# Stick-breaking projections moved from the projection stage into the dilated attention

**Profile.** The page is one execution under the profiler, slowest core; times in us unless marked ns, Lnnn a source line. Parts: engine busy times, 40 slices in busy tenths (PEclk is TensorE's granted clock), DMA queues, the critical chain, the costliest instruction groups (busy, mean ns, idle before and its releaser), DMA issues.

```text
span 2695.8 us, 46622 instructions; the slowest of 8 cores (2669.8 to 2695.8 us)
## 1 busy us (share of the span) xinstructions
PE 2365.1 (88%) x13168; PEld 985.6 (37%) x13168; DVE 1957.3 (73%) x2870; ACT 1926.9 (71%) x2689; POOL 289.1 (11%) x307
## 2 busy tenths in 40 slices
PE   1899899787872778999989988999999999999999
PEld 0344444444440233333333333333333333333443
DVE  0866754566775877898788888888888888887522
ACT  1444332688773777979978988898899889899352
POOL 2534332000003000000000000000000000000010
PEclk9999999666675788999999999999999999999999
DMA  8222221411005368635732654364356356446473
GB/s 150 81 89 88 79 79 49 134 48 48 17 15 150 108 137 176 126 117 136 135 102 96 130 126 90 103 129 124 98 121 118 100 146 124 102 101 114 128 141 86
DMA packets 140277, 285.75 MB, mean 106 GB/s; under 512 B 32384, under 2 KB 71424, under 8 KB 140032
## 3 DMA queue, kind: packets, MB, share of 16 engines
q0 software_dynamic: 34432, 104.35, 23.8%
q1 hardware_dynamic: 105600, 178.43, 20.7%
HBM read 328.34 MB, written 58.72 MB: 144 GB/s over the span
## 4 chain that ended last, share of the span: by engine, by line
PE 64%; issue 9%; DVE 8%; ACT 8%; DMA 5%; POOL 4%; POOLq 2%; DVEq 0%; SPq 0%; ACTq 0%; another core or an unknown queue 0%
PE pb L962 19%; PE pb L976 11%; PE pb L887 5%; PE pb L916 5%; PE pb L300 4%; PE pb L902 4%; PE pb L900 4%; PE pb L940 3%; POOL t L456 3%; PE pb L622 2%; ACT P L652 2%; PE pb L281 2%; PE pb L606 2%; POOLq L150 2%; PE pb L609 2%
## 5 line engine op out<-in xcount | busy, mean ns | idle before, releaser
L962 PE MATMUL pb<-h2T,ring 128*128 128x512 bf16 x2816 | 678.6, 382 | 12.4 <-DMA ring<-wgu 6.8
L1009 ACT ACTIVATE E<-pb 128x1024 bf16<-128x1024 f32 (+1 forms) x576 | 562.1, 976 | 129.8 <-PE pb L887 89.4
L962 PEld LDWEIGHTS pb<-h2T,ring 128*128 128x128 bf16 x2816 | 252.4, 98 | 355.2 <-issue 96.6
L1124 DVE TENSOR_TENSOR E<-E,X 128x2048 bf16<-128x2048 bf16 x256 | 312.6, 1221 | 57.2 <-ACT X L1020 55.4
L976 PE MATMUL pb<-Wd,actT 128*128 128x512 bf16 x1408 | 337.5, 384 | 6.8 <-DVE actT L1171 6.8
L1020 ACT ACTIVATE X<-pb 128x1024 bf16<-128x1024 f32 (+1 forms) x288 | 281.4, 977 | 85.1 <-PE pb L902 79.3
L1243 POOL DMA_DIRECT2D ring<-wgu x176 | 93.3, 530 | 2025.7 <-PE pb L962 1679.9
L1014 ACT ACTIVATE sp<-sp 128x1024 bf16<-128x1024 bf16 (+1 forms) x288 | 291.0, 1014 | 10.2 <-DVE sp L1114 9.5
L887 PE MATMUL pb<-q,kv 64*128 64x512 bf16 (+1 forms) x1152 | 225.2, 386 | 68.8 <-DMA q<-qs 35.3
L1087 DVE TENSOR_SCALAR E<-E 128x2048 bf16<-128x2048 bf16 (+1 forms) x288 | 191.9, 666 | 68.0 <-ACT E L1009 67.5
L1114 DVE TENSOR_TENSOR sp<-E 128x1024 bf16<-128x1024 bf16 (+1 forms) x288 | 190.2, 660 | 47.1 <-DVE E L1107 34.7
(11 more groups left out here) (94 smaller groups left out, 3230.9 us busy)
## 6 DMA issues: line engine op xcount, KB each, us to landing
ring<-wgu POOLq DMA_DIRECT2D x176, 512.0 KB, 6.1
kv<-kv SPq DMA_DIRECT2D x144, 256.0 KB, 3.2
xs<-x SPq DMA_DIRECT2D x32, 512.0 KB, 3.7
xr<-x SPq DMA_DIRECT2D x32, 512.0 KB, 4.1
x<-xr SPq DMA_DIRECT2D x32, 512.0 KB, 2.9
xy<-x SPq DMA_DIRECT2D x32, 512.0 KB, 3.5
out<-xy SPq DMA_DIRECT2D x32, 512.0 KB, 2.8
V<-vdil SPq DMA_DIRECT2D x8, 1024.0 KB, 6.5
```

What stands on the lines that cost most here:

```text
L962: m = e.matmul(K.banks[MIX.bank[(kind, n)]], lhsT=K.ring[n % 3][:, c, sl(1 if up else 0, 128)], rhs=K.h2T[t % 2][:, c, :], start=(c == 0), ...
L1009: e.activation(out=K.E[i % 4][:, par, :, seen(i)], in_=K.pb[0][:].rearrange("p (h t) -> p h t", h=2)[:, :, seen(i)], func=AF.Exp).then_inc ...
L1124: a = e.tensor_tensor(out=ei[:].rearrange("p r h t -> p r (h t)"), in0=ei[:].rearrange("p r h t -> p r (h t)"), in1=K.X[n % 2][:].rearrang ...
```

**Starting point.**

| what | value |
|---|---|
| time, median of 3 runs | 2697.64 us (2696.77 to 2698.85) |
| profiled execution, its own time | 2697.41 us |
| its span on the slowest core (core 5) | 2695.8 us |
| spans of the eight cores | 2669.8 to 2695.8 us |
| busy over the span | TensorE 88%, VectorE 73%, ScalarE 71%, GpSimd 11% |
| TensorE's first matmul | about 50 us |
| last projection work, first dilated work | about 485 us |
| last dilated work | 810 us |
| 480 to 490 us: TensorE busy, DMA share | 7.4 us, 0.95 |

**Reference program.**

```python
h = _rmsnorm(x, attn_norm_w[l])
proj = jnp.einsum('bsd,de->bse', h, w_in[l])          # 1024 -> 3072
qa, ka, va = proj[..., 0:512], proj[..., 512:1024], proj[..., 1024:1536]
qs, ksb, vs = proj[..., 1536:2048], proj[..., 2048:2560], proj[..., 2560:3072]
qa = _apply_rope(_rmsnorm(heads(qa, 8), q_norm_w[l]), cos, sin)
ka = _apply_rope(_rmsnorm(heads(ka, 8), k_norm_w[l]), cos, sin)
# 8 heads: (window, dilation) = (128,1), (512,4), (2048,16), merged by softmax denominators
o_dil = _dilated_attention(qa, ka, heads(va, 8))
# 8 heads: sigmoid breaks, strictly causal
o_sb = _stick_breaking(heads(qs, 8), heads(ksb, 8), heads(vs, 8))
mixed = concat(_rmsnorm(merge(o_dil), ...), _rmsnorm(merge(o_sb), ...))
x = x + mixed @ w_out[l]
h = _rmsnorm(x, ffn_norm_w[l])
x = x + (silu(h @ w_gate[l]) * (h @ w_up[l])) @ w_down[l]
```

**Modification.**

- The projections for the stick-breaking heads (96 products of 8 matmuls each) leave the projection stage. That stage now writes its normed, transposed activations (`hT`) to DRAM, and the dilated stage reads them back and does the projections between its units. They use one PSUM bank.
- The dilated sums use three tiles of one bank (256 queries each) instead of two tiles of two banks (512 queries); the piece that crosses into the next tile is a step of its own (`PX`).
- The values of the dilated heads have one buffer for each dilation instead of two.
- In the projection stage the streams of ScalarE and VectorE are split more finely, the copy into `qkT` moves from VectorE to ScalarE, and some tiles have three or four buffers instead of two or three. The identity matrix is made first, and three of six weight loads are issued later.
- The first loads of the mix and the scaling of the output weights are done in the last quarter of the dilated stage.

```diff
+def pool_ident(e, K):
+    e.memset(K.ident[:], 1.0).then_inc(K.s_fill, 1)
+    e.wait_ge(K.s_fill, 1)
+    e.affine_select(out=K.ident[:], in_=K.ident[:], pattern=[[-1, 128]], base=0, channel_multiplier=1,
+                    compare_op=ALU.is_equal, fill=0.0).then_inc(K.s_fill, 1)
+    e.wait_ge(K.s_fill, 2)
+    e.drain().then_inc(K.s_ident, 1)
...
 def proj_streams():
     nt, qt, qk, vs = ([] for _ in range(4))
...
     for b in range(NB):
         G = b // 4
-        xl.append((("xl", b), 6.0, [("hn", b - 3)]))
...
-        a_norm.append((("hc", b), 1.02, [("nt", b), ("vs", 16 * (G - 1) - 1), ("qk", 4 * (G - 1) - 1)]))
+        a_h.append((("hc", b), 1.02, [("nt", b), ("vs", 4 * (G - 1) - 1), ("qk", 4 * (G - 1) - 1), ("ho", G - 2)]))
         for part in range(2):
             qk.append((("qk", b, part), 1.8, [("hc", b)]))
-        a_qk.append((("qsq", b), 1.02, [("qk", b), ("rot", b - 2)]))
-        d_qk.append((("qsum", b), 1.15, [("qsq", b)]))
+        a_qsq.append((("qsq", b), 1.02, [("qk", b), ("rot", b - 3)]))
+        d_sum.append((("qsum", b), 1.2, [("qsq", b)]))
         a_qk.append((("ql", b), 0.22, [("qsum", b)]))
         a_qk.append((("qr", b), 0.22, [("ql", b)]))
         d_qk.append((("qn", b), 1.25, [("qr", b), ("t2", b - 2), ("cos", b - 2)]))
         if b % 4 == 0:
             rl.append((("rl", G), 2.5, [("tab", G - 2)]))
...
         qt.append((("qt", b), 0.6, [("rot", b)]))
-        d_out.append((("qtc", b), 0.7, [("qt", b)]))
-
-        vs.append((("vs", 16 * G + b % 4), 1.8, [("hc", b)]))
-        a_out.append((("vc", b), 0.6, [("vs", 16 * G + b % 4), ("vo", b - 2)]))
+        a_t.append((("qtc", b), 1.02, [("qt", b)]))
+        vs.append((("vs", b), 1.8, [("hc", b)]))
+        a_v.append((("vc", b), 0.6, [("vs", b), ("vo", b - 2)]))
         vo.append((("vo", b), 2.5, [("vc", b)]))
         if b % 4 == 3:
-            for kind, n in SBP:
-                m = 16 * G + 4 + (n if kind == "kq" else 8 + n)
-                vs.append((("vs", m), 1.8, [("hc", b)]))
-                needs = [("vs", m), ("ko", 8 * G + n - 4) if kind == "kq" else ("so", G - 2)]
-                if n % 2 == 0:
-                    a_out.append((("oa", m), 0.6, needs))
-                else:
-                    d_out.append((("od", m), 0.7, needs))
-                if kind == "kq":
-                    ko.append((("ko", 8 * G + n), 2.5, [("oa" if n % 2 == 0 else "od", m)]))
-            so.append((("so", G), 4.0, [("oa", 16 * G + 14), ("od", 16 * G + 15)]))
-    return {"PE": [nt, qt, qk, vs], "ACT": [a_norm, a_qk, a_out], "DVE": [d_norm, d_qk, d_out], "POOL": [rope, rot],
-            "SP": [xl, rl, vo, ko, so]}
-
...
 def pool_proj(e, K):
-    for j in range(6):
-        e.dma_start(out=K.W[j][:], in_=K.win_d[:, sl(j, 512)].rearrange("(c p) e -> p c e", p=128)).then_inc(K.s_w[j], 16)
+    def weights(j):
+        w = K.W[j] if j < 3 else K.Wsb[j - 3]
+        e.dma_start(out=w[:], in_=K.win_d[:, sl(j, 512)].rearrange("(c p) e -> p c e", p=128)).then_inc(K.s_w[j], 16)
+
+    pool_ident(e, K)
+    for j in range(3):
+        weights(j)
     pool_consts(e, K)
     e.wait_ge(K.s_wCS, 1)
...
+            if 2 <= n < 5:
+                weights(n + 1)
...
 def sp_proj(e, K):
...
+            e.wait_ge(K.s_hc, 4 * n + 4)
+            e.dma_start(out=K.h_d[n], in_=K.hT[n % 2][:]).then_inc(K.s_ho[n % 2], 16)
...
+UNITS = [dict(p=p, r=r, c=c, kb=kb, last=kb + 2 == NB // r)
+         for p in range(4) for r in (16, 4, 1) for c in range(r) for kb in range(0, NB // r, 2)]
+CPS = [u for u, a in enumerate(UNITS) if a["r"] == 16]
+ADS = [u for u, a in enumerate(UNITS) if a["r"] != 16]
+FINAL = [u for u, a in enumerate(UNITS) if a["r"] == 1 and a["kb"] % 4 == 2]
+CROSS = [u for u, a in enumerate(UNITS) if not a["last"]]
+PAIR_UNITS = len(UNITS) // 4
 
 def unit_width(u):
     return 384 if UNITS[u]["last"] else 512
 
+def freed_by(u):
+
+    if u < 0:
+        return ("cp", -1)
+    return ("cp", CPS.index(u)) if UNITS[u]["r"] == 16 else ("ad", ADS.index(u))
+
+def through(u):
+
+    if u < 0 or UNITS[u]["last"]:
+        return ("PV", u)
+    return ("PX", CROSS.index(u))
+
+def last_of(p, k):
+
+    return max((u for u, a in enumerate(UNITS) if a["p"] == p and a["r"] == (16, 4, 1)[k]), default=-1)
+
 def dil_streams():
...
+        p = a["p"]
+        S.append((("S", u), 0.3, [("ex", u - 2)]))
+        ex.append((("ex", u), 0.08 + 0.9 * f, [("S", u), through(u - 4)]))
         mk.append((("mk", u), 0.05 + 0.64 * f, [("ex", u)]))
-        crosses = a["kb"] % 4 == 2 and not a["last"]
-        PV.append((("PV", u), 0.75, [("mk", u), ("vl", 3 * a["p"] + k), freed_by(a["g"] + crosses - 2)]))
...
         if a["r"] == 16:
...
+            a_ev.append((("cp", CPS.index(u)), 0.7, [("PV", u), ("om", 8 * p - 1)]))
+        else:
+            d_ev.append((("ad", ADS.index(u)), 0.95, [("PV", u), ("cp", 16 * p + 15)]))
+            if u in FINAL:
+                n = FINAL.index(u)
+                a_rec.append((("dl", n), 0.6, [("ad", ADS.index(u)), ("om", n - 2)]))
+                a_rec.append((("de", n), 0.6, [("dl", n)]))
+                d_div.append((("om", n), 0.7, [("de", n), ("od", n - 2)]))
+                od.append((("od", n), 2.5, [("om", n)]))
+    for G in range(8):
+        hl.append((("hl", G), 6.0, [("vs", 12 * (G - 1) - 1)]))
+        for n in range(12):
+            m = 12 * G + n
+            vs.append((("vs", m), 1.8, [("hl", G)]))
+            needs = [("vs", m), ("ko", 8 * G + n - 4) if n < 8 else ("so", G - 2)]
+            if n % 2 == 0:
+                a_out.append((("oa", m // 2), 0.6, needs))
+            else:
+                d_out.append((("od_", m // 2), 0.7, needs))
+            if n < 8:
+                ko.append((("ko", 8 * G + n), 2.5, [("oa" if n % 2 == 0 else "od_", m // 2)]))
+        so.append((("so", G), 4.0, [("oa", 6 * G + 5), ("od_", 6 * G + 5)]))
+
+    early = [("S", 3 * PAIR_UNITS - 1), ("ko", 63), ("so", 7)]
+    pf.append((("pf", 0), 4.0, early))
+    for c in range(8):
+        pf.append((("pf", 1 + c), 6.0, early[:1] + [("ws", c - 2)]))
+        ws.append((("ws", c), 3.1, [("pf", 1 + c)]))
+    ring.append((("rg", 0), 2.0, early[:1]))
+    return {"PE": [PV, S, vs], "ACT": [a_ev, a_rec, a_out, ex], "DVE": [d_ev, d_div, d_out, mk], "POOL": [ring, ws],
+            "SP": [vl, od, hl, ko, so, pf]}
+
+DIL = Turns(dil_streams(), {"S": {7: None}},
+            {"vs": ("S", lambda m: ("oa" if m % 2 == 0 else "od_", m // 2))})
 
 def pe_dil(e, K):
-    started = set()
-
-    def sums_free(g):
-        kind, n = freed_by(g)
+    def sums_free(u):
+        kind, n = freed_by(u)
         if n >= 0:
             e.wait_ge(K.s_cp if kind == "cp" else K.s_ad, n + 1)
 
+    def add(u, b, at, n, tile, to, fresh):
+
+        a = UNITS[u]
+        w = K.V[(16, 4, 1).index(a["r"])][:, b, a["c"], :] if a["r"] > 1 else K.V[2][:, b, :]
+        t = K.banks[4 + tile % 3]
+        for h in range(2):
+            e.matmul(t[sl(h, 64), to:to + n], lhsT=w[:, sl(h, 64)], rhs=K.P[u % 4][:, h, at:at + n], start=fresh, stop=True,
+                     skip_group_check=True)
+        for h in range(2):
+            m = e.matmul(t[sl(h, 64), 256 + to:256 + to + n], lhsT=K.ones[:], rhs=K.P[u % 4][:, h, at:at + n], start=False,
+                         stop=True, skip_group_check=True)
+        return m
+
     def products(u):
         a = UNITS[u]
...
-        pieces = []
-        base = c % 2 * 256 if r == 16 else kb % 4 * 128
-        pieces.append((kb, 0, 256, a["g"], base))
-        if a["last"]:
-            pieces.append((kb + 1, 256, 128, a["g"], base + 128))
-        elif kb % 4 == 0:
-            pieces.append((kb + 1, 256, 256, a["g"], base + 128))
-        else:
-            pieces.append((kb + 1, 256, 128, a["g"], base + 128))
-            pieces.append((kb + 1, 384, 128, a["g"] + 1, 0))
-        for b, at, n, g, to in pieces:
-            fresh = g not in started
-            if fresh:
-                started.add(g)
-                sums_free(g - 2)
-            w = v[:, b, c, :] if r > 1 else v[:, b, :]
-            t = K.pb[2 + g % 2]
-            for h in range(2):
-                e.matmul(t[sl(h, 64), to:to + n], lhsT=w[:, sl(h, 64)], rhs=pt[:, h, at:at + n], start=fresh, stop=True,
-                         skip_group_check=True)
-            for h in range(2):
-                m = e.matmul(t[sl(h, 64), 512 + to:512 + to + n], lhsT=K.ones[:], rhs=pt[:, h, at:at + n], start=fresh,
-                             stop=True, skip_group_check=True)
-        m.then_inc(K.s_pv, 1)
+        e.wait_ge(K.s_v[k], 16 * (a["p"] + 1))
+        if a["kb"] == 0:
+            sums_free(u - 3)
+        add(u, a["kb"], 0, 256, u, 0, a["kb"] == 0)
+        add(u, a["kb"] + 1, 256, 128, u, 128, False).then_inc(K.s_pv, 1)
+
+    def cross(i):
+        u = CROSS[i]
+        sums_free(u - 2)
+        add(u, UNITS[u]["kb"] + 1, 384, 128, u + 1, 0, True).then_inc(K.s_px, 1)
 
     def scores(u):
         a = UNITS[u]
```

(240 more changed lines are left out.)

222 lines of the change are left out of this document (88 added, 134 removed).

**Outcome.** The edit saved 3.5% of the run time.

The change makes the kernel faster: 2603.28 us (median, 2598.29 to 2603.68) against 2697.20 us, a ratio of 0.9648 with a 95% interval of 0.9631 to 0.9665. The forecast was 2,553 us, range 2,500 to 2,640. In some executions the cores of one die run at a lower granted clock and take longer; the times here leave these out, and the rows are of cores that kept their clock.

The account below looks back on a forecast made before the run. The prediction took TensorE to bound the projection stage, then VectorE, and TensorE the mix, left alone; 2,698 - 185 (projection stage) + 65 (dilated stage) - 25 (into the mix) = 2,553 us, range 2,500 to 2,640.

Parts of the forecast that it names:

- The projection stage: Projection stage: half its matmuls leave, VectorE limits next at about 255 us with waits, stage ends near 300 us, 185 us less.
- the start: Head of the projection stage: TensorE, idle the first 50 us while weights load, starts near 30 with half coming later.
- The clock: Dilated stage: denser TensorE work raises the granted clock from 0.67, shrinking its 260 us of old work toward 190.
- The dilated stage: Dilated stage with the moved projections: 370 us of TensorE work, taken as 390 us against 325, 65 us more.
- Into the mix: Passage from dilated stage to mix, 810 to 835 us: loads and output-weight scaling come earlier, 25 us less.
- The strongest way to the other side: Dilated stage: clock stays at 0.5, stage takes 700 instead of 325 us, kernel ends near 2,860; slower was given 0.04.

**Why the prediction was right in direction and 50 us too hopeful.**

The forecast was 2,553 us: 185 us less in the projection stage, 65 more in the dilated stage and 25 less on the way into the mix. Measured were 2,603 us.

**The main cause.** The kernel is 94 us faster because 768 matmuls of 128x512, half of those in the projection stage, left a stage that TensorE limited (it was busy 180 of 200 us) and went to a stage where they cost little. The projection stage became 183 us shorter; 25 us of that are what making the identity matrix first, alone, brought in the kernel before; the rest belongs to the matmuls together with the finer streams and added buffers, which no run separated. The dilated stage became 88 us longer. Of its growth only 34 us belong to 672 of the 768 matmuls, 168 us of work at 0.25 us each: with seven of the eight matmuls of each projection left out, the stage took 388 instead of 422 us, at a granted clock of 0.70 instead of 0.95. The denser work raises the clock from mostly the lower level of 1.2 GHz to nearly always 2.4 GHz, which gives back 79 to 89 us, mostly on the old work, and it fills 45 to 54 us in which TensorE was idle (the bounds come from two cores, one of which lacks some 50 matmul records). Those 134 us are more than the whole gain. The clock was 0.64 to 0.70 in the three versions of the stage where TensorE is busy 74 to 78% of the time, and 0.95 where it is busy 89%. The Trainium skill ("TensorE: Matmul & The Clock Gate", Part 1: The HAM clock gate) says that this gate has just two levels and is set by how busy TensorE has lately been; these traces agree.

**The projection stage, forecast 185 us shorter: it became 182.8 us shorter, in part by luck.** The forecast let TensorE start at 30 us, then took 255 us for VectorE as the next limit at 6.6 us a block, and rounded 285 up to 300. The stage ended at 293.6. TensorE's first transposes came at 13.0 and its first projection at 22.2 us, and from there the stage took 271 us, so an earlier start and a longer run made up for each other. VectorE's own work was as forecast, 219.5 us or 6.9 a block. From 50 to 293 us it is busy 203 of 243 us (84%) and TensorE 79%; VectorE is the busiest, but the chain through it, ScalarE and GpSimd leaves it idle a sixth of the time, and no run tested which of them limits. The step that failed here is the start, taken for an effect of half the weights coming later: with all six loads back at the start the stage ended 2 us later (5 in the median of the cores). In the kernel before, TensorE had waited 54.9 us for GpSimd's signal that the identity matrix was made, which stood behind the weight loads. Making the identity first, alone, in the kernel before, brought the dilated stage 24.7 us forward and the kernel from 2,697 to about 2,670 us.

**The clock, forecast to rise and to shrink 260 us of old work to 190: right.** With no projections in the stage at all the old work kept TensorE busy 270 us at 0.64. With them, 385 us less 768 matmuls at 0.25 us leaves 193 us for it, an estimate. Forecast were 370 us of busy TensorE in all; measured are 375 on the slowest core and 385 where nearly all matmuls are recorded.

**The dilated stage, forecast 65 us longer: too small, it grew by 87.7.** The failed step is the 390 us taken for the whole stage over 370 us of TensorE work. TensorE's work was up to 15 us more, and the 20 us left for idle time were 38 to 47. Some 10 us of the idle time is a wait for the activations, whose load stands in the DMA queue behind the values at the head of the stage. And the smaller sums were counted as work of VectorE that fits beside the rest, while with no projections in it at all the stage took 363 us against 334 before. An add of half the size takes 899 ns where the full one took 1,631. How those 29 us divide between the sums, the split products, the single value buffers and the stores that moved in is open.

**Into the mix, forecast 25 us less: wrong, about nothing (+14.4 in the pause, -12.9 in the mix).** This is the larger miss. The prediction took the loads to be early because they were placed in the last quarter of the stage, and did not read what stands ahead of them in their queue: the list of early loads begins with keys and queries, which wait for the last projection's store. That landed at 713.8 us, and eight loads of output weights with scalings on GpSimd, through two staging tiles, then stood alone until 749 us. With the weights ahead of the keys in that list the pause fell from 39.4 to 8.1 us and the kernel to about 2,571 us; with all early loads taken back, the time stayed at 2,598 us.

The 12.9 us that the mix gains are of the size by which cores of one kernel differ there. But the medians of the cores also fall, from 1,849 to 1,842 us, and with the early loads taken back the median is 1,855. At the head of the mix the cause can be seen. While GpSimd scales the weights (835 to 860 us before), three of VectorE's four products of this kind (L1107) take 1.14, 1.15 and 1.42 us instead of 0.42, 0.42 and 0.69, and its first evacuation comes 26.0 us after its first work instead of 15.6. The timeline of core 5 before:

```profile
835.21 5.70 POOL L1252 TENSOR_SCALAR Wo<-xr,wcol_sb 128x1024 bf16<-128x1024 f32 x2 [19.81 <-DMA xr<-w_out]
838.31 1.14 DVE L1107 TENSOR_TENSOR E<-E,u 128x512 bf16<-128x512 bf16 x1
861.85 0.69 DVE L1133 CAST ost<-pb 128x512 bf16<-128x512 f32 x1 [0.18 <-PE pb L916]
```

And of core 6 after:

```profile
756.88 0.42 DVE L1151 TENSOR_TENSOR E<-E,u 128x512 bf16<-128x512 bf16 x1
770.65 0.69 DVE L1177 CAST ost<-pb 128x512 bf16<-128x512 f32 x1 [0.18 <-PE pb L962]
```

With the scaling put back behind the stop, that product takes 1.15 us again. The Trainium skill ("GPSIMD Engine Reference", section 1, Specifications) says that GpSimd shares its SBUF interfaces with VectorE, to the cost of VectorE's instructions with two SBUF inputs; these rows agree with it. Before, a load of queries also stands behind the output weights in its queue, and TensorE waits 7.4 us for it. How much of the delay is VectorE's own was not separated.

**The strongest way to the other side**, the clock staying at its lower level with a 700 us stage, did not come about: 422 us, at 0.95.

**What to carry to other kernels.**

Work of a stage that one engine limits is well moved to a stage where that engine is starved and its clock is low for it: price it by what the stage grows, not by its own time (34 us for 168 here). But count what has to come along: evacuations, loads, stores and the rebuilt sums made up the other 54 us of this stage's growth. An early load is early only if nothing ahead of it in its queue waits for late work, so read the queue's order, not the place in the program. And see what a first idle stretch waits for before giving it to bandwidth: one small matrix signalled late had cost 27 us.

**What was not expected of the hardware.**

- In the kernel before, GpSimd's records show the six weight loads issued in 5.4 us, the identity done by 9 us and all constants by 12 us. Yet TensorE was released only at 54.9 us, near the end of the loads, by a drain behind them, and GpSimd's own next work came at 54.9 too. With the identity and its drain ahead of the same six loads, and no drain behind them, TensorE's first work was at 9.8 us and GpSimd's next work at 18.6. Of the 45 us at the start, 25 reached the stage's end.
- A smaller sum is not proportionally cheaper: VectorE adds of 512 elements took 899 ns against 1,631 ns for 1,024 (55%). ScalarE's copy of 512 elements from PSUM into fp32 with a stride of 16 took 1,056 ns, where an evacuation of as many elements into bf16 took 600 ns; a ScalarE function of as many elements from SBUF to SBUF, fp32 without a stride, took 630 ns.
